# Neighbourhood attention: value and sum products in 32-column tiles, reciprocals over 256 columns and spread by copies

### What is the reference?

```python
s_win = einsum('brqhd,brkwhd->bhrqkw', qg, kb) * scale + bias      # 8 x 16 window
s_win = where(col_ok, s_win, NEG_INF)
s_ctx = einsum('brqhd,bchd->bhrqc', qg, kc) * scale                # 256 context tokens
p = softmax(concatenate([s_win, s_ctx], -1))
o = einsum('bhrqkw,brkwhd->brqhd', p_win, vb) + einsum('bhrqc,bchd->brqhd', p_ctx, vc)
y = concatenate([y_c, y_d], -1) * silu(z)
x = x + gate * (y @ w_out)
out = rms_norm(x, final_norm_g)
```

### What was edited?

Each 64-column product of the values becomes two 32-column ones, so four matmuls with tiles of 32 columns stand side by side over both heads. The sums of the left 256 query columns of a group go to one 32-partition quarter of bank 5 and those of the right 256 to the quarter beside it, in 32-column tiles; all value products of a step come first, then all sums. VectorE copies and inverts 256 columns, and eight copies of 32 partitions x 256 columns spread the reciprocals over 128 partitions x 512 columns (`NDB`, a free part of `GATE`) ahead of the gate's multiply.

```diff
+    no_b = sem("na_recips_spread")
...
-    ND = AR.alloc([512], F32)
+    ND = AR.alloc([256], F32)
+    NDB = GATE[:, 1, 0:512]
...
                 for h in range(2):
-                    pe.matmul(bank(4)[64 * h:64 * (h + 1), q0:q0 + ni * 128], VA[:, j, hg, 128 * h:128 * h + 64],
-                              PT[n % 3][:, h, o * 128:(o + ni) * 128], start=(p == 0), stop=last, skip_group_check=True)
+                    for d in range(2):
+                        r = 64 * h + 32 * d
+                        pe.matmul(bank(4)[r:r + 32, q0:q0 + ni * 128], VA[:, j, hg, 128 * h + 32 * d:128 * h + 32 * (d + 1)],
+                                  PT[n % 3][:, h, o * 128:(o + ni) * 128], start=(p == 0), stop=last, skip_group_check=True)
+            for c, (j, i0, ni, s0, o) in enumerate(pack):
+                q0 = (i0 - 4 * G) * 128
+                last = p == LASTP and c == len(pack) - 1
                 for h in range(2):
-                    m = pe.matmul(bank(5)[64 * h:64 * (h + 1), q0:q0 + ni * 128], VA[:, j, hg, 64:128],
-                                  PT[n % 3][:, h, o * 128:(o + ni) * 128], start=(p == 0), stop=last, skip_group_check=True)
+                    for half in range(2):
+                        lo, hi = max(q0, 256 * half), min(q0 + ni * 128, 256 * (half + 1))
+                        if lo < hi:
+                            r = 64 * h + 32 * half
+                            m = pe.matmul(bank(5)[r:r + 32, lo - 256 * half:hi - 256 * half], VA[:, j, hg, 64:96],
+                                          PT[n % 3][:, h, o * 128 + lo - q0:o * 128 + hi - q0], start=(p == 0), stop=last, skip_group_check=True)
             m.then_inc(np_pe, 1)
...
-            dve.tensor_copy(ND, bank(5)).then_inc(no_d, 1)
+            dve.tensor_copy(ND, bank(5)[:, 0:256]).then_inc(no_d, 1)
             dve.wait_ge(no_d, u + 1)
             dve.reciprocal(ND, ND).then_inc(no_r, 1)
...
-            dve.tensor_tensor(NSZ[u % 2], NSZ[u % 2], ND, op=ALU.mult).then_inc(no_g, 1)
+            for h in range(2):
+                for half in range(2):
+                    r = 64 * h + 32 * half
+                    for to in range(2):
+                        k = dve.tensor_copy(NDB[64 * h + 32 * to:64 * h + 32 * (to + 1), half * 256:(half + 1) * 256], ND[r:r + 32, :])
+            k.then_inc(no_b, 1)
+            dve.wait_ge(no_b, u + 1)
+            dve.tensor_tensor(NSZ[u % 2], NSZ[u % 2], NDB, op=ALU.mult).then_inc(no_g, 1)
```

### What did one profiled run look like?

The page is one execution under the profiler, slowest core; times in us unless marked ns, Lnnn a source line. Parts: engine busy times, 40 slices in busy tenths (PEclk is TensorE's granted clock), DMA queues, the critical chain, the costliest instruction groups (busy, mean ns, idle before and its releaser), DMA issues.

```text
span 1174.1 us, 18969 instructions; the slowest of 8 cores (1158.0 to 1174.1 us)
## 1 busy us (share of the span) xinstructions
PE 1007.0 (86%) x6260; PEld 407.5 (35%) x6260; DVE 638.1 (54%) x837; ACT 695.5 (59%) x909; POOL 107.7 (9%) x167
## 2 busy tenths in 40 slices
PE   4778988868998998988898886899899999989874
PEld 1234443522332332322344443343343333323321
DVE  1438786634233323232579885662413867775767
ACT  2237774577898997988766552412134767754522
POOL 4121110000000000000011112100100000001213
PEclk9779999988999999999999998999999999998987
DMA  9993554570111110605112337311520133033647
GB/s 173 172 245 67 120 92 59 86 156 1 38 48 38 47 39 10 110 2 143 37 55 99 117 108 173 106 53 20 78 26 5 11 46 63 1 90 55 145 96 244
DMA packets 58330, 96.10 MB, mean 82 GB/s; under 512 B 17399, under 2 KB 39383, under 8 KB 57853
## 3 DMA queue, kind: packets, MB, share of 16 engines
q0 software_dynamic: 39376, 38.47, 23.0%
q1 hardware_dynamic: 18862, 56.43, 15.1%
HBM read 100.53 MB, written 16.81 MB: 100 GB/s over the span
## 4 chain that ended last, share of the span: by engine, by line
PE 55%; DVE 16%; issue 10%; DMA 9%; ACT 8%; DVEq 1%; another core or an unknown queue 1%; POOL 0%; ACTq 0%; SPq 0%; POOLq 0%
PE PS L767 7%; PE PS L1585 6%; PE PS L778 6%; PE PS L783 5%; DMA YT<-w_ada 4%; ACT ARENA L826 3%; PE PS L1485 3%; PE PS L799 3%; PE PS L956 3%; PE PS L1562 3%; PE PS L1246 2%; PE PS L1597 2%; PE PS L1617 2%; PE PS L1019 2%; DMA ARENA<-x 2%
## 5 line engine op out<-in xcount | busy, mean ns | idle before, releaser
L826 ACT ACTIVATE ARENA<-PS 128x1024 bf16<-128x1024 f32 (+1 forms) x296 | 279.3, 1014 | 46.3 <-PE PS L767 44.9
L1679 ACT ACTIVATE ARENA<-PS 128x1024 bf16<-128x1024 f32 (+1 forms) x112 | 108.2, 994 | 68.1 <-PE PS L1597 68.1
L767 PE MATMUL PS<-ARENA 64*128 64x512 bf16 (+1 forms) x592 | 117.1, 393 | 19.2 <-ACT ARENA L826 9.4
L778 PE MATMUL PS<-ARENA 128*64 128x512 bf16 (+1 forms) x592 | 118.9, 398 | 9.4 <-DVE YT L840 9.3
L783 PE MATMUL PS<-ARENA 128*64 128x512 bf16 (+1 forms) x592 | 115.7, 387 | 5.7 <-DVE ARENA L836 5.5
L1585 PE MATMUL PS<-HT,W 128*128 128x512 bf16 (+1 forms) x416 | 96.1, 377 | 0.2 <-ACT ARENA L1657 0.2
L846 DVE TENSOR_SCALAR YT<-PS,VT 128x512 bf16<-128x512 f32 (+1 forms) x20 | 13.9, 697 | 146.0 <-PE PS L799 146.0
L973 PE MATMUL PS<-ARENA,YT 128*128 128x512 bf16 x288 | 70.8, 400 | 9.0 <-DVE ARENA L1146 7.4
L956 PE MATMUL PS<-HT,W 128*128 128x512 bf16 (+1 forms) x320 | 70.1, 374 | 9.7 <-ACT ARENA L1069 6.0
L767 PEld LDWEIGHTS PS<-ARENA 64*128 64x128 bf16 x592 | 30.4, 93 | 130.2 <-issue 130.2
L1485 PE MATMUL PS<-W,YT 128*128 128x512 bf16 x256 | 61.8, 400 | 7.9 <-DVE YT L1730 4.6
(11 more groups left out here) (218 smaller groups left out, 1592.6 us busy)
## 6 DMA issues: line engine op xcount, KB each, us to landing
YT<-w_ada POOLq DMA_DIRECT2D x12, 1024.0 KB, 11.6
XTB<-x SPq DMA_DIRECT2D x16, 512.0 KB, 7.2
xs<-ARENA SPq DMA_DIRECT2D x16, 512.0 KB, 2.9
W<-w_in POOLq DMA_DIRECT2D x6, 1024.0 KB, 31.2
out<-ARENA SPq DMA_DIRECT2D x12, 512.0 KB, 4.9
ARENA<-ARENA SPq DMA_DIRECT2D x64, 82.7 KB, 2.1
ARENA<-x SPq DMA_DIRECT2D x10, 512.0 KB, 4.4
ARENA<-ARENA SPq DMA_DIRECT2D x64, 65.8 KB, 2.0
```

The lines of the kernel that those rows point to most:

```text
L767: m = pe.matmul(PSt[n % 2][:, h * 512:h * 512 + qn], KT[64 * h:64 * (h + 1), kt * 128:(kt + 1) * 128], QT[64 * h:64 * (h + 1), p, q0:q0 + ...
L778: pe.matmul(bank(4 + u % 2)[64 * h:64 * (h + 1), 0:qn], VA0[:, kt, 128 * h:128 * h + 64], PTs[n % 4][:, h, 0:qn], start=first, stop=last)
L826: act.activation(PTs[n % 4][:, :, 0:qn], PSt[n % 2][:, :].rearrange("p (a n) -> p a n", a=2)[:, :, 0:qn], AF.Exp, scale=0.125).then_inc(at ...
L1679: act.activation(PT[n % 3][:, :, 0:used], PSt[n % 2][:, :].rearrange("p (h q) -> p h q", h=2)[:, :, 0:used], AF.Exp).then_inc(ne_a, 1)
```

### How fast was the old version?

| | |
|---|---|
| time, median of 3 | 1172.33 us (1171.96 to 1174.77) |
| profiled execution: span of the slowest core | 1174.1 us (cores 1158.0 to 1174.1) |
| busy over the span | PE 1007.0 us (86%), ACT 695.5 (59%), DVE 638.1 (54%), POOL 107.7 (9%) |
| TensorE busy in 877 to 1055 us | 162.59 of 178 us, granted clock 0.98 |
| L1617, value products | 288 matmuls, 50.4 us busy; 15.5 us idle before them for DVE L1741 |
| L1719, copy of bank 5, 128x512 f32 | 16, mean 692 ns |
| L1721, reciprocal, 128x512 f32 | 16, mean 3353 ns, 53.6 us busy |
| L1728, L1730, the two multiplies of the finish | 16 each, 685 and 692 ns |
| L1741, bias multiply | 112, 52.8 us busy |

### What was predicted before the run?

The prediction took TensorE as busy nearly all the time, waiting about a microsecond in most units for VectorE's bias multiply. VectorE's 11 us plus a little for semaphores, against some 8 us saved on TensorE, gave +3.5: 1176 us, range 1167 to 1186.

### Faster or slower?

Change in run time: +1.6%.

| | before | changed |
|---|---|---|
| median, 6 runs each | 1173.55 us | 1196.12 us |
| ratio (95% interval) | 1 | 1.0156 (1.0124 to 1.0189) |
| span of the profiled execution | 1174.1 us | 1187.4 us |

The change made the kernel slower by 0.0156 x 1173.55 = 18.3 us. 1176 with 1167 to 1186 had been forecast: the direction was right, and the size was short by a factor of five.

The account below looks back on a forecast made before the run.

Parts of the forecast that it names:

- the forecast of 11 us for VectorE: Attention loop: later bias multiplies add 3.8 us per head group of four units, 11 us over three head groups.
- 8 us back from TensorE: TensorE: halved softmax sums save 9 us, of which some 8 count.
- the small terms: Added to VectorE's 11 us: a little for semaphores.
- The price of a spreading copy: VectorE's finish: eight copies at 0.15 to 0.2 us each back to back, 1.5 us with the added wait.
- A shorter divide starts the next multiply no earlier: VectorE: divide shortens by about 1.9 us, but the multiply at 961.54 equally awaits its exponentials, so starts no earlier.
- the forecast's own branch: Alternative case in the prediction: with 0.3 us a copy instead, the time would be about 1186 us.
- About zero where ScalarE's bias exponential intervenes: One unit of each head group's four, holding ScalarE's bias exponential: about zero added, against +1.5 us in two others.
- The order of VectorE's work costs, not its sum: VectorE: its sum hardly changes, its order does; the multiply behind the finish comes 1.5 us later.
- The last head group hides it: Last head group: the added VectorE time is hidden under the output projection.
- Eight of nine us of TensorE's saving count: TensorE's softmax sums: about 0.11 us saved 72 times and 0.05 us 24 times, 9 us; some 8 count.

### Why was the prediction right in direction and wrong in size?

**The main cause.** VectorE's work behind each of the 16 units grew, and TensorE waits for it. From a unit's last product VectorE runs almost without a gap until the bias multiply of the next unit's step 3: copy, reciprocal, a multiply, the gate, the finish. That stretch grew from 6.60 to 7.38 us: the copy and the reciprocal gave back 1.9 us, eight copies took 2.47, and 0.2 went at the multiply between them. With the eight copies left out the kernel took 1147.8 us, 2.3% below the kernel before; with them it is 1.6% above. With only VectorE's part of the change it was 1.3% slower. TensorE's waits for bias multiplies from 890 to 1050 us are 7.7 to 10.3 us on the eight cores before, 18.0 in the changed kernel and 2.5 without the copies.

**The sum, and the steps that failed.** Over 12 units the kernel before took 151.2 us. The change's products on TensorE with VectorE as before (the products alone) brought 146.7 (-4.6). The stretch's 0.78 us x 12 adds about 9.4, an estimate from the two chains; that makes 156, and 157.0 us was measured with TensorE kept busy by extra matmuls in its wait. The changed kernel took 163.6: the remaining 6.6 us is TensorE's clock, as far as those matmuls held it up and cost nothing themselves. The last head group added 5.8 us. Against this stands the forecast of 11 us for VectorE, 8 us back from TensorE, and nothing else, +3.5 with the small terms. So the size failed in two terms that were put at nothing, the clock (6.6) and the last head group (5.8), and in one that was too large, the products' saving (4.6 over the 12 units in place of 8). The term for VectorE, 11 us against 10.3, came out right, but by luck: it rests on the next two errors, which cancel.

**The price of a spreading copy: wrong.** The prediction took 0.15 to 0.2 us for a copy of 32 x 256 f32, from the time per element of a copy of 4096 bf16 elements. They took 0.288 us each and started 0.30 us apart (eight in 2.37 us). The trace before had the warning: copies of 256 and 512 f32 elements out of PSUM took 425 and 692 ns, which makes an estimate of 158 ns for the part that does not depend on the length, and the smallest bias multiplies, 256 columns, took 285 ns. The Trainium skill ("VectorE: DVE Perf Modes", Two Vector instructions with no wait between them) says that an instruction whose operand starts in another group of 32 partitions than the last one's is held until all earlier ones have finished; each of these copies changes its output's group, and the pitch of 0.30 us on a duration of 0.288 us agrees with that. The same page of the Trainium skill (The TRN2 errata, and The perf-mode tier table) gives a fixed term of about 150 cycles at 0.96 GHz and two f32 elements a cycle for such a copy, which makes an estimate of 290 ns for 256 elements; the trace has 288.

**A shorter divide starts the next multiply no earlier: wrong.** The prediction held that step 2's bias multiply, at 961.54 us, waits for its exponentials as much as for the reciprocal. An exponential did end near that moment, but it was step 3's. Step 2's had ended at 959.54 us; only the reciprocal, to 961.62, held the multiply. So 1.9 us off the divide did count: with the new products and VectorE as before the time was 0.9959 of that before, and with a shorter copy and reciprocal on top, and no spreading copies, 0.9771, some 22 us less. The two errors went in opposite directions: the prediction had the stretch 1.5 us longer, with cheap copies and no gain from the divide, and it grew by 0.78. With the copies at 0.3 us and the divide's gain denied, the forecast's own branch gave 1186 us; with the divide's gain allowed and the cheap copies it would have been faster than before.

**About zero where ScalarE's bias exponential intervenes: wrong.** That unit grew most, from 12.71 to 15.20 us on the core looked at. With the extra matmuls in TensorE's wait it took 13.62, against 12.36 with the products alone: 1.3 us by VectorE's stretch, and 1.6 by the clock.

**The order of VectorE's work costs, not its sum: wrong.** The copies moved out of the finish into the divide left the kernel 2.1% slower than before, the finish moved behind step 3's multiply 2.4% slower. In the first the stretch to step 3's multiply is 7.39 us, the same parts in another order; in the second the wait stands one step later (1.88 us at step 4). VectorE takes its instructions in order, each step from 2 on needs a multiply from it, and in neither place was there slack for the added time. A place that spreads the finish over several steps was not tried, so whether one exists is open.

**The last head group hides it: wrong, 5.8 us.** The output projection's first tile of each query group reads what the finish writes, and on one and the same core its three waits grew from 1.47, 1.58 and 1.58 us to 3.77, 3.93 and 3.97. That is 7.0 us, more than the group grew. It is VectorE's part that costs here: the group took 72.5 us before (median over the cores), 74.0 with the products alone, 78.4 with VectorE's part alone and 78.3 with both.

**Eight of nine us of TensorE's saving count: half right.** The 32-column products run four side by side at no cost (29.7 us busy for what took 29.8), and the sums' saving is real (40.5 us busy against 48.3). But alone it gave 4.8 us, ratio 0.9959, since VectorE's stretch holds TensorE in the same loop: the waits for bias multiplies grew to 11.8 us and more.

**What was not in the prediction: the clock.** Behind waits of 0.67 and 1.38 us the granted clock fell to its lower level for 3 to 4 us, and eight projection matmuls took 2.96 us instead of 1.90. Length alone does not tell: a wait of 2.11 us in another unit of the same core was followed by products at the full clock, and in the kernel before, waits of up to 1.0 us passed with the clock at 1.00 from 890 to 1050 us (on the core with those waits; 0.98 to 1.00 on all). Twelve extra matmuls ahead of the long wait took the unit from 15.20 to 13.62 us, and the 12 units from 163.6 to 157.0. The Trainium skill ("TensorE: Matmul & The Clock Gate", HAM oscillation — how this bites in real kernels) describes a kernel whose waits between bursts of matmuls return the engine to the lower clock again and again; this trace agrees, at 0.91 to 0.95 of the full clock from 890 to 1070 us against 0.96 to 1.00 before.

### What carries over to other kernels?

A coincidence in time is not a wait: before calling a shorter instruction worthless, count the steps and find which exponential, copy or product the next instruction really needs, and when that one ended. Price many short VectorE instructions by a short one in the trace, at its full duration each, never by the slope of a long one. Where TensorE waits for an in-order engine once a unit, time added to that engine was paid in full here (0.78 us a unit for 9.4 us, measured 10.3 with the clock held up) and again in the clock. Time taken off it is gained only until the wait is gone: against the products alone, the kernel without copies has a stretch of 5.02 us in place of 6.60, 19 us over 12 units by estimate, and its 12 units are 10.8 us shorter (135.9 against 146.7), as step 3's product no longer waits. And a term of a sum can come out right while its parts do not.

### What did the runs show of the hardware?

- Added TensorE work made the loop faster: 12 matmuls of 256 columns (1.48 us) in 9 of the 12 units shortened it by 6.6 us, with the granted clock at 0.97 to 0.98 in place of 0.91 to 0.95.
- Which units lose the clock differs between cores that run the same program: the first unit takes 12.30 us on seven cores and 13.77 on one, while without copies all eight cores agree to 0.1 us over 12 units (135.9 us).
- Four tiles of 32 columns cost in busy time what two of 64 did (29.7 and 29.8 us for 72 pieces of 512 columns), though they are twice as many matmuls and weight loads (288 against 144).
